# A converting weight load spread over four supertiles, and a reordered beginning, in a fused decoder block

## What was changed

- The norm gains get a tile of their own (`gains`), loaded right behind the first chunk of x; VectorE's first step waits for it and no longer for `cpk`. The x loads go first, the small constants behind them into another buffer, and VectorE prepares those after the rotary stage.
- GpSimd asks for two blocks at once, and for the next two after the roots of the first norm. `wpp` is loaded later.
- Each block has a supertile of 0 to 3 (`STORE_ST`) in which its bf16 copy is stored: 4, 4, 9 and 7 blocks. Up to and including that one it is loaded with conversion, later from the copy. So there are 24, 20, 16 and 7 converting loads in the first four supertiles, and 4, 4, 9 and 7 stores.
- GpSimd asks for its loads up to the fourth supertile, the last four of each turn between the norm's roots and the residual adds (`est`).

```diff
@@ -28,8 +28,16 @@
 B_MR0, B_MS0, B_MR1, B_MS1, B_RO1, B_SO1, B_RO0, B_SO0 = 12, 13, 14, 15, 16, 17, 18, 19
 B_WO, B_PG = 20, 22
-C_DT, C_XI, C_ZF, C_GF, C_GMIX, C_GPLE, C_END = 0, 512, 1024, 1536, 2560, 2568, 2576
+C_ZF, C_XI, C_DT, C_GF, C_END = 0, 512, 1024, 1536, 2560
+G_MIX, G_PLE, G_END = 0, 8, 16
 W_MASK, W_WST, W_END = 0, 128, 640
+
+
+STORE_ST = {b: 0 for b in (3, 9, 15, 21)}
+STORE_ST.update({b: 1 for b in (0, 6, 12, 18)})
+STORE_ST.update({b: 2 for b in (1, 4, 5, 7, 10, 13, 16, 19, 22)})
+STORE_ST.update({b: 3 for b in (2, 8, 11, 14, 17, 20, 23)})
+CAST_ST = 4
 MG_PLAN = [(0, 0), (1, 0), (0, 4), (1, 4)]
@@ -260,9 +271,15 @@
         def slot_in(s, b):
             k = b % NRING
-            if s == 0:
-                return ring_cast[k], 16 * (b // NRING + 1)
-            return ring_in[k], 16 * ((s - 1) * (NBLK // NRING) + b // NRING + 1)
+            casts = plain = 0
+            for s2 in range(s + 1):
+                for b2 in range(k, NBLK, NRING):
+                    if (s2, b2) <= (s, b):
+                        casts += s2 <= STORE_ST[b2]
+                        plain += s2 > STORE_ST[b2]
+            if s <= STORE_ST[b]:
+                return ring_cast[k], 16 * casts
+            return ring_in[k], 16 * plain
         def blk(b):
             return v3(ring[:, b % NRING], 8, 512)
@@ -284,14 +301,14 @@
-        GFm = cpk[:, C_GF:C_GMIX]
-        GMIX = cpk[:, C_GMIX:C_GPLE]
-        GPLE = cpk[:, C_GPLE:C_END]
+        GMIX = gains[:, G_MIX:G_PLE]
+        GPLE = gains[:, G_PLE:G_END]
-        wsp = Fp[:, 0, :]
+        wsp = Xr[:, 3, :]
@@ -598,6 +615,8 @@
                         h.wait_ge(gated, 8 * s + dt - 1)
                     elif s > 0:
                         h.wait_ge(*full("rr", s - 1, 3, 1))
+                    elif dt == 0:
+                        h.wait_ge(const_dve, 6)
                     evict(("sg", s, dt), Bp[:, dt % 2], AF.Silu)
                 h.wait_ge(*full("mix", s, 7))
                 for c in range(NCH):
@@ -828,27 +847,32 @@
-            h.wait_ge(ws_in, 16)
...
-            h.tensor_copy(out=br4[0:1], in_=v3(hi2[0:1, :], 4, 128).unsqueeze(2).to_broadcast([1, 4, 4, 128])).then_inc(const_dve, 1)
-            h.wait_ge(cpk_in, 16)
+            def constants():
+                h.wait_ge(ws_in, 16)
+                h.tensor_tensor(out=v3(wsT[:], 4, 128), in0=v3(wsp[:, W_WST:W_END], 4, 128),
+                                in1=wsp[:, W_MASK:W_WST].unsqueeze(1).to_broadcast([128, 4, 128]), op=ALU.mult).then_inc(const_dve, 1)
...
+                h.tensor_copy(out=br4[0:1], in_=v3(hi2[0:1, :], 4, 128).unsqueeze(2).to_broadcast([1, 4, 4, 128])).then_inc(const_dve, 1)
+            h.wait_ge(gains_in, 16)
             for c in range(NCH):
                 a_tr(0, c)
             for s in range(nst):
                 nxt = s + 1 < nst
                 for c in range(NCH):
                     qk(s, c)
+                if s == 0:
+                    constants()
+                    h.wait_ge(cpk_in, 16)
                 for c in range(NCH):
                     sv(s, c)
                 for dt in range(8):
@@ -905,21 +929,25 @@
                 h.wait_ge(ms_done, steps[0])
                 h.tensor_tensor(out=st[:, 1:2], in0=st[:, 1:2], in1=mh[:, 0:1], op=ALU.pow).then_inc(out_sem, 1)
-            def cast_load(b):
+            def cast_load(s, b):
                 k = b % NRING
-                if b >= NRING:
-                    h.wait_ge(*full(*block_last_group(0, b - NRING)))
-                    h.wait_ge(wsc_out[b - NRING], 16)
+                i = s * NBLK + b - NRING
+                if i >= 0:
+                    h.wait_ge(*full(*block_last_group(i // NBLK, i % NBLK)))
+                    if STORE_ST[i % NBLK] == i // NBLK:
+                        h.wait_ge(wsc_out[i % NBLK], 16)
                 h.dma_start(out=v3(ring[:, k], 8, 512), in_=wall_d[b, :, :, :]).then_inc(ring_cast[k], 16)
             loads = [0]
-            def release(s, n):
-                if s == 0:
-                    for _ in range(n):
-                        if loads[0] < NBLK:
-                            cast_load(loads[0])
-                            loads[0] += 1
+            def release(n):
+
+                for _ in range(n):
+                    s, b = loads[0] // NBLK, loads[0] % NBLK
+                    if s < min(CAST_ST, nst):
+                        loads[0] += 1
+                        if s <= STORE_ST[b]:
+                            cast_load(s, b)
             def load_p(s, c):
                 i = 4 * s + c
@@ -942,11 +970,11 @@
             h.dma_start(out=ident[:], in_=ident_d[:, :]).then_inc(id_in, 16)
             h.memset(ones2[:], 1.0).then_inc(const_pool, 1)
             h.memset(mh[:], -0.5).then_inc(const_pool, 1)
-            release(0, NRING)
-            h.dma_start(out=wpp[:], in_=wpp_d[:, :, :]).then_inc(wpp_in, 16)
+            release(2)
             h.wait_ge(const_pool, 2)
             for c in range(NCH):
                 rstd(st_a[:, c], "a", 0, c, a_rstd)
+            release(2)
             h.wait_ge(cpk_in, 16)
             for s in range(nst):
                 nxt = s + 1 < nst
@@ -955,12 +983,15 @@
                 for c in range(NCH):
                     h.wait_ge(rope_done, 4 * s + c + 1)
                     h.tensor_tensor(out=kz[:, c, :], in0=hp_rot(s, c)[:, 512:1024], in1=ZFm, op=ALU.mult).then_inc(kz_done, 1)
-                release(s, 2)
+                release(2)
                 for c in range(NCH):
                     i = 4 * s + c
                     h.wait_ge(sv_eps, i + 1)
                     h.tensor_tensor(out=st_sv[:, c, 3:4], in0=st_sv[:, c, 2:3], in1=mh[:, 0:1], op=ALU.pow).then_inc(sv_rstd, 1)
-                release(s, 10)
+                release(6)
+                if s == 0:
+                    h.dma_start(out=wpp[:], in_=wpp_d[:, :, :]).then_inc(wpp_in, 16)
+                release(4)
                 if s % 8 == 0:
                     if s > 0:
                         h.wait_ge(state_done, 4 * s)
@@ -971,17 +1002,18 @@
                     i = 4 * s + c
                     h.wait_ge(ret_eps, i + 1)
                     h.tensor_tensor(out=st_rs[:, c, 4:8], in0=st_rs[:, c, 0:4], in1=mh[:, 0:4], op=ALU.pow).then_inc(ret_rstd, 1)
-                    release(s, 1)
+                    release(1)
                 for c in range(3):
                     load_p(s, c)
                 if nxt:
                     for c in range(NCH):
                         rstd(st_a[:, c], "a", s + 1, c, a_rstd)
-                release(s, 4)
+                release(4)
                 for c in range(NCH):
                     rstd(st_d[:, c], "d", s, c, d_rstd)
                     if c == 1:
                         load_p(s, 3)
+                release(4)
                 est(s, 0)
                 est(s, 1)
                 est_tail(s, 0)
@@ -1004,19 +1036,20 @@
                 i = 4 * s + c
                 if s > 0:
                     h.wait_ge(svn_done, 4 * (s - 1) + c + 1)
-                elif c == 0:
-                    h.wait_ge(const_dve, 1)
                 h.dma_start(out=Fp[:, c], in_=x_d[128 * i:128 * (i + 1), :]).then_inc(x_in[c], 16)
             def load_xr(s, c):
                 i = 4 * s + c
                 if s > 0:
                     h.wait_ge(xr_out[c], 16 * s)
+                elif c == 3:
+                    h.wait_ge(const_dve, 1)
                 h.dma_start(out=Xr[:, c], in_=x_d[128 * i:128 * (i + 1), :]).then_inc(xr_in[c], 16)
             loads = [0]
             def release(n):
+
                 for _ in range(n):
                     i = loads[0]
                     if i >= nst * NBLK:
@@ -1024,21 +1057,24 @@
                     loads[0] += 1
                     s, b = i // NBLK, i % NBLK
                     k = b % NRING
-                    if s == 0:
-                        h.wait_ge(ring_cast[k], 16 * (b // NRING + 1))
+                    if s == STORE_ST[b]:
+                        h.wait_ge(*slot_in(s, b))
                         h.dma_start(out=wsc_d[b, :, :, :], in_=v3(ring[:, k], 8, 512)).then_inc(wsc_out[b], 16)
-                    else:
-                        if s == 1:
+                    elif s > STORE_ST[b]:
+                        j = i - NRING
+                        if s == STORE_ST[b] + 1:
                             h.wait_ge(wsc_out[b], 16)
-                            h.wait_ge(wsc_out[(b - NRING) % NBLK], 16)
-                        j = i - NRING
                         h.wait_ge(*full(*block_last_group(j // NBLK, j % NBLK)))
+                        if STORE_ST[j % NBLK] == j // NBLK:
+                            h.wait_ge(wsc_out[j % NBLK], 16)
                         h.dma_start(out=v3(ring[:, k], 8, 512), in_=wsc_d[b, :, :, :]).then_inc(ring_in[k], 16)
+            for c in range(NCH):
+                load_x(0, c)
+                if c == 0:
+                    h.dma_start(out=gains[:], in_=gains_d[:, :]).then_inc(gains_in, 16)
```

(53 more changed lines are left out.)

## The computation

```python
h = rms_norm(x, g_mixer)
q, k, v, ret_gate, su, sv, sgu_gate, merge_ret, merge_sgu = split(h @ w_in)      # 1024 -> 8192
ret = unit_norm(retention(rotary(q), rotary(k), v)) * silu(ret_gate)               # recurrent over chunks of 128
sgu = spatial_gating(gelu(su), gelu(sv), ws, bs) * silu(sgu_gate)                  # unit_norm(sv), mixing within a chunk
merged = sigmoid(merge_ret) * (ret @ w_ret_out) + sigmoid(merge_sgu) * (sgu @ w_sgu_out)
x = x + merged @ w_out
x = x + sigmoid(rms_norm(x, g_ple) @ w_ple_gate) * (p @ w_ple_proj)
return rms_norm(x, g_final)
```

## Where the time went without the edit

| | before |
|---|---|
| time, median of 3 | 3263.02 us |
| profiled execution | 3262.07 us, span 3260.5 us |
| TensorE busy | 3083.2 us (95%), 16384 matmuls |
| VectorE, ScalarE, GpSimd busy | 56%, 31%, 18% |
| first matmul | 45.12 us |
| HBM read, written | 512.37 MB, 58.72 MB |
| converting loads, stores, plain loads of blocks | 24, 24, 360 |

### Profiler output for the unedited kernel

How to read it: one execution, slowest core, us unless ns; L and a number is a source line. 1 busy time by engine, 2 the same in 40 slices (tenths; PEclk the granted TensorE clock), 3 DMA queues, 4 the chain that set the end, 5 groups by cost and what they waited for, 6 DMA issues and landing times.

```text
span 3260.5 us, 50561 instructions; the slowest of 8 cores (3250.2 to 3260.5 us)
## 1 busy us (share of the span) xinstructions
PE 3083.2 (95%) x16384; PEld 1489.9 (46%) x16384; DVE 1810.7 (56%) x3654; ACT 1015.7 (31%) x1584; POOL 577.3 (18%) x868
## 2 busy tenths in 40 slices
PE   3888999999999999999999999999999999999997
PEld 1343444444444444444444444444444444444453
DVE  3155465564647546465564646556475464646645
ACT  1222333323333332332323323332333323323331
POOL 1012022130201202012130211303012130211302
PEclk9989999999999999999999999999999999999999
DMA  7998444544435444444544445444354544445433
GB/s 178 213 226 224 169 149 155 188 170 157 163 141 188 174 166 161 154 165 155 188 168 148 171 142 189 169 156 175 139 180 155 176 168 160 156 152 184 166 117 120
DMA packets 98752, 544.46 MB, mean 167 GB/s; under 512 B 11074, under 2 KB 19266, under 8 KB 46148
## 3 DMA queue, kind: packets, MB, share of 16 engines
q1 hardware_dynamic: 76324, 477.74, 41.2%
q0 software_dynamic: 22176, 63.48, 9.0%
HBM read 512.37 MB, written 58.72 MB: 175 GB/s over the span
## 4 chain that ended last, share of the span: by engine, by line
PE 75%; DVE 9%; issue 6%; DMA 6%; POOL 3%; ACT 1%; DVEq 0%; SPq 0%; POOLq 0%; ACTq 0%
PE bank L343 39%; PE bank L335 15%; PE bank L414 6%; PE bank L437 5%; PE bank L349 3%; DMA ring<-wall 2%; DVE Hp L677 2%; DMA Xr<-x 2%; POOL Xr L934 1%; DVE Fp L673 1%; PE bank L479 1%; PE bank L477 1%; DVE F L824 1%; DVE Fp L674 1%; DMA Fp<-x 1%
## 5 line engine op out<-in xcount | busy, mean ns | idle before, releaser
L335 PE MATMUL bank<-ring,hT 128*128 128x512 bf16 x4096 | 929.0, 388 | 31.5 <-DVE Fp L674 23.7
L343 PE MATMUL bank<-hT,ring 128*128 128x512 bf16 x4096 | 899.8, 380 | 7.8 <-DMA ring<-wall 7.8
L335 PEld LDWEIGHTS bank<-ring,hT 128*128 128x128 bf16 x4096 | 405.2, 100 | 546.2 <-issue 99.2
L343 PEld LDWEIGHTS bank<-hT,ring 128*128 128x128 bf16 x4096 | 398.6, 98 | 479.7 <-issue 12.7
L542 ACT ACTIVATE junk<-Xr 128x1024 bf16<-128x1024 f32 x128 | 134.9, 1054 | 581.7 <-DVE Xr L804 499.3
L973 POOL TENSOR_TENSOR st_rs<-st_rs,mh 128x4 f32<-128x4 f32 x64 | 64.8, 1012 | 1267.9 <-DVE st_rs L747 1267.9
L717 DVE TENSOR_TENSOR Bp<-bank,cpk 128x512 bf16<-128x512 f32 x64 | 42.4, 683 | 432.4 <-PE bank L359 432.4
L343 PE MATMUL bank<-retT,ring 128*128 128x512 bf16 x1024 | 237.5, 380 | 21.9 <-ACT retT L579 21.9
L414 PE MATMUL bank<-ring,mergedT 128*128 128x512 bf16 x1024 | 231.8, 382 | 22.2 <-DVE mergedT L796 16.2
L437 PE MATMUL bank<-ring,h1T 128*128 128x512 bf16 x1024 | 243.3, 381 | 0.0
L343 PE MATMUL bank<-gu,ring 128*128 128x512 bf16 x1024 | 238.4, 381 | 2.4 <-DMA ring<-wall 2.4
(11 more groups left out here) (85 smaller groups left out, 3403.2 us busy)
## 6 DMA issues: line engine op xcount, KB each, us to landing
ring<-wsc SPq DMA_DIRECT2D x360, 1024.0 KB, 6.3
Fp<-x SPq DMA_DIRECT2D x64, 512.0 KB, 11.9
Xr<-x SPq DMA_DIRECT2D x64, 512.0 KB, 9.2
out<-Xr POOLq DMA_DIRECT2D x64, 512.0 KB, 5.0
ring<-wall POOLq DMA_DIRECT2D x24, 1024.0 KB, 19.5
wsc<-ring SPq DMA_DIRECT2D x24, 1024.0 KB, 17.8
cs<-cstab SPq DMA_DIRECT2D x16, 384.0 KB, 9.2
pb<-p POOLq DMA_DIRECT2D x64, 64.0 KB, 3.8
```

What stands on the lines that cost most here:

```text
L335: ins = h.matmul(o, lhsT=hv[:, kt, chunk(c)], rhs=w[:, kt, :], start=(kt == 0), stop=(kt == 7))
L343: ins = h.matmul(o, lhsT=w[:, kt, chunk(m)], rhs=src[:, kt, :], start=(kt == 0), stop=(kt == 7))
```

## Expected

It took TensorE to bound the steady part (196 us a supertile) and transfers the first supertile. Terms 18 + 30 - 12 - 12, about 24 us to 30 us gained, gave 3235 us, range 3208 to 3258.

## Timing with the edit

The kernel now needs 0.81% more time.

The changed kernel took 3288.11 us against 3263.74 us of the kernel before (medians of 5 each): ratio 1.0081, 95% interval 1.0064 to 1.0098, about 26 us slower. The forecast was 3235 us, in a range of 3208 to 3258. In some executions one die of the chip runs at a lower granted clock and takes longer; such executions are left out of the ratios and of every median in the experiments, so of two experiments only one and two times are left, and they are given without an interval.

A forecast was written before the change was run, and what follows sets the result against it.

The forecast's parts named there:

- x would land earlier: Beginning of the first supertile: two converting loads, wpp and the wait for constants leave x's way, about 18 us gained.
- 20 stores less: First supertile: 20 of 24 stores leave, 58 us of engine time; about 30 us of TensorE's shortfall comes back.
- The price: Supertiles 1 to 3: extra converting loads and GpSimd's wait before its residual adds, charged 12 us each.
- 12 us for transfers: Supertiles 1 to 3: 20, 16 and 7 converting loads replace plain ones, charged 4 us a supertile.
- the hold of GpSimd's residual adds: Three boundaries: GpSimd waits for a slot freed by the last gate matmul before its residual adds, about 4 us each.
- The strongest way to the other side: Supertiles 1 to 3: eight cores' converting loads starve TensorE 20 us or more each, plus GpSimd's waits; about 3290 us.

## Looking back

### Why the prediction was wrong

**The first supertile came out right in its sum, partly by luck.** (A supertile ends here with the last matmul group of its embedding projection.) The prediction said that x would land earlier and that 20 stores less would let TensorE run, worth 18 + 30 = 48 us together. Measured on the profiled cores: the first supertile ends at 247.4 us instead of 295.9, 48.5 us. The split was off, and the two errors cancelled: with the reordered beginning and all stores back in the first supertile that end came at 285.5 us, so the beginning alone is worth 10 us, and sparing the stores on top of it 38. The supertile was bound by transfers (the transfer engines 97% busy from 40 to 300 us with the stores back), so an earlier x does not come through in full.

**The price was wrong, and with it the sign.** This is the step that failed. The sum charged 12 us for transfers and 12 us for the hold of GpSimd's residual adds (they stand behind a load request that waits for a slot) in supertiles 1 to 3. They lost 74 us: 219, 233 and 211 us each against 195 to 197. In those three supertiles TensorE stood idle 57.8 us more than before, 37.8 for transfers and 20.0 for other engines, and its matmuls were busy 16.1 us longer, at a granted clock of 0.95, 0.93 and 0.97 where the kernel before shows 0.98 to 0.99.

**The main cause is the order of GpSimd's instructions.** Its requests for converting loads share one instruction stream with its computing, and each side waits behind the other. With the same 67 converting loads, but blocks 4 and 5 asked for ahead of the key decays and no request at the boundary that waits for the gate matmuls, the kernel takes 0.9898 of the time before (0.9868 to 0.9928) instead of 1.0081: 60 us come back, and supertiles 1 to 3 take 208, 198 and 199 us. Against the kernel before that is 33 us gained.

- *The hold of the residual adds* was named and set at 4 us a boundary, without a working. Put alone into the kernel before, with no transfer touched, the same wait costs 7.9 us a supertile. Three times that is an estimated 24 us of the 74 (17 us of idle TensorE and 7 us of longer matmuls). The term was half of what it should have been: the adds begin about 13 us later than they could, and the chain adds, root, scaling, rotary stage absorbs only some 5 us of it.
- *The late requests* were missing from the sum: it had no term for the time between a slot's coming free and the request for its next block. In fact the request for blocks 4 and 5 stood behind four key decays, which wait for the rotary stage, and went out 20 us after the slots were free. TensorE waited 10.4 us for block 4 in supertile 1, 10.5 us in supertile 2, then 12.8 us for block 6, whose plain load SyncE sends only behind two stores that wait for those converting loads, and 4.1 us in supertile 3 for a plain load that SyncE sent behind such a store: 38 us. With the hold's 24 us that is 62 of 74; the other 12 are mostly the rest of the longer matmuls.
- *Whether the two make each other worse is not shown.* Asking earlier alone gave 16 us, a free boundary alone 27 us, both together 60; each of these is known to within 9 to 13 us, so the sum of 43 us and the 60 us are not clearly apart. On the median core of the profiled executions the savings in supertiles 1 to 3 simply add up: 29 and 34 us alone, 66 together. The two orders do touch: while the adds are held, a request put ahead of the key decays still stands behind the adds; while the request stands behind the decays, freeing the boundary moves it by only 9 us.

**One term was missing altogether.** The drain that ends GpSimd's program took 8.80 us instead of 1.61 us. It did so on every core of every kernel with 67 converting loads, the one with both orders mended included, and on none with 24. The prediction put the end of the kernel at nothing; these 7.2 us are over a quarter of the net loss. Why the drain takes longer stays open.

**The volume was not the main cause.** The strongest way to the other side was set at 3290 us, next to the measured 3288, but mainly for converting loads that slow each other on eight cores. With the order mended and the same converting loads, TensorE ran a supertile in 198 us while the transfer engines were 90% busy, and the three supertiles lost 15 us in all, which bounds what the volume can still cost. Nor did a converting load get dearer in engine time: a MB cost 6.6 us of all engines up to 260 us, as in the kernel before, and 5.8 us in supertile 1. The volume does lengthen a transfer in flight, and so what a late request costs: the plain load of block 6 took 20.5 us to land in supertile 2, where such a load takes 6.3 us in the median of the kernel before. The mechanism given for that case was wrong in the main and its size right by luck; the part of it that held is GpSimd's waits, which it had on top.

The requests cannot simply move to SyncE. The Trainium skill, "DMA: Bandwidth & Descriptors", section "SWDGE vs HWDGE vs iDMA", says that a transfer that converts its type can be issued only from GpSimd. This case's traces agree as far as they go: all 67 converting loads are issued by GpSimd and run on queue q0, and none is issued elsewhere.

### What to carry to other kernels

When loads are issued from an engine that also computes, cost each by its place in that engine's instruction stream: from when its slot is free to when the instruction is reached, and what stands behind its own wait. A sum of transfer time against matmul time shows only whether a stretch can fit, not whether the requests go out in time; here a supertile with 90% busy transfer engines lost about 2 us, and one request that went out 20 us late cost 10.4 us. When work is spread over later stages, look at what each of those stages has on its chain, because the same wait that was free in the first can be on the path in the next. And compare the ends of the two traces as well as their middles: 7.2 us sat behind the last instruction that computes.

### What the hardware showed that was not expected

In the run with blocks 4 and 5 asked for early, the profiled core 4 took 236.7 us for supertile 1 while core 6 took 210.9 us with the same program. The trace shows a granted clock of 0.81 on cores 4 and 5, and on no other, from 340 to 420 us; TensorE was 92 to 99% busy in those windows (core 4):

```profile
340.00:360.00 20.00, 19.82 (x76) 8.30 (x77) 0.00 (x0) 5.37 (x9) 1.05 (x2) 0.81 0.50 81
360.00:380.00 20.00, 19.12 (x98) 9.78 (x97) 8.76 (x26) 6.06 (x9) 2.15 (x3) 0.81 0.89 215
380.00:400.00 20.00, 19.82 (x98) 9.80 (x98) 13.48 (x45) 6.54 (x10) 2.65 (x3) 0.81 0.84 198
```

Ahead of it, at 300 to 340 us, the clock was 0.76 and 0.71 around a transfer wait of 3.8 us. What brought it to a steady 0.81 was not tested; it widens the spread of that run (spans of 3241.5 to 3272.9 us over the cores). With both edits the cores lie within 3212.7 and 3225.2 us at 0.982 to 0.984.
